# Expert layers with two doubled experts, their order chosen on chip, and three weight places in turn in layer 2

### What does this kernel compute?

```python
N_EXPERTS = N_GROUPS * EXPERTS_PER_GROUP     # 4 * 8
def _hier_moe(x, w_group, b_group, w_router, b_router, w1, w3, w2):
    g_logits = (x @ w_group).astype(jnp.float32) + b_group
    grp = jnp.argmax(g_logits, -1)
    ...
    top_p, top_i = lax.top_k(jax.nn.softmax(e_logits, -1), TOP_K)    # TOP_K = 2
    ...
    def expert_block(args):
        xs, e = args
        return (jax.nn.silu(xs @ w1[e]) * (xs @ w3[e])) @ w2[e]

    yb = lax.map(expert_block, (xb, block_expert))
    y = yb.reshape(-1, d) * row_w[:, None].astype(x.dtype)
    return jax.ops.segment_sum(y, rows, num_segments=t + 1)[:t]
```

### What was edited?

Experts 0 to 5 keep their places. Among experts 6 to 31 the two with most tokens are found on chip; they go to places 10 and 21 and get two blocks each, and the others fill the places left in the order of their numbers. So 34 blocks in 17 pairs always run, with 32 loads of weights; spare blocks are for what is still beyond that (an expert of the first six with over 64 tokens, a third such expert, or one with over 128). SyncE reads the expert of each place from 6 on from a table that VectorE writes. Layer 2 uses its three weight places in turn, and SyncE loads by place instead of by pair. The loops over main pairs are unrolled.

```diff
--- before.py
+++ after.py
@@ -51,10 +51,15 @@
 BLOCKS_PER_EXPERT = -(-SEQ // SLOTS)
 MOST_SPARE = 2 * SEQ // (SLOTS + 1)
 SPARE = MOST_SPARE + MOST_SPARE % 2
-ROWS = (EXPERTS + SPARE) * SLOTS
-PAIRS_MAIN, PAIRS_SPARE = EXPERTS // 2, SPARE // 2
+
+
+FIXED, DOUBLE = 6, (10, 21)
+BLOCKS = EXPERTS + 2 + SPARE
+ROWS = BLOCKS * SLOTS
+PAIRS_MAIN, PAIRS_SPARE = EXPERTS // 2 + 1, SPARE // 2
 PAIRS_ALL = PAIRS_MAIN + PAIRS_SPARE
-BLOCKS = EXPERTS + SPARE
+BLOCK_PLACE = sorted([*range(EXPERTS), *DOUBLE])
+LAST_BLOCK = [max(n for n, p in enumerate(BLOCK_PLACE) if p == q) for q in range(EXPERTS)]
 STEPS = 2 * NT
...
@@ -1129,13 +1139,15 @@
                     (hg_in[3], 16 * G_HEADS), (hg_in[4], 16 * G_HEADS), (ret_in[0], 16 * R_HEADS)]
                 m.past = layer - 1
 
-            def slots(m, i, q, b, early):
+            def slot(m, place):
+
+                return place % m.n_slots, place // m.n_slots + 1
+
+            def spare_slots(m, i, q, b):
 
                 if m.layer == 1:
                     return (2 * b, q + 1), (2 * b + 1, q + 1)
-                if early is not None:
-                    return (((0, 1), (1, 1)), ((2, 1), (0, 2)))[early]
-                return (1, i), (0, i + 1)
+                return (0, i - PAIRS_MAIN + 12), (1, i - PAIRS_MAIN + 12)
 
         moe1 = Moe(1, 256, ("w_gate", "w_up", "w_down"), stream[:, 22528:22528 + 608], 0)
         moe1.gain = gains[:, 2, :]
...
@@ -1210,20 +1222,45 @@
                                   ALU.is_equal).then_inc(spread, 1)
             step(dve.tensor_copy(m.cnt, bank[1][:, NT * EXPERTS:(NT + 1) * EXPERTS]))
 
+
+            some = slice(FIXED, EXPERTS)
+            step(dve.scalar_tensor_tensor(m.one[:, some], m.cnt[:, some], float(SLOTS), m.r_key[:, some], ALU.mult, ALU.add))
+            for n in (1, 0):
+                step(dve.tensor_reduce(m.top[:, n:n + 1], m.one[:, some], AX_X, ALU.max))
+                step(dve.tensor_tensor(m.last[:, n, some], m.one[:, some],
+                                       m.top[:, n:n + 1].to_broadcast([P, EXPERTS - FIXED]), ALU.is_equal))
+                if n:
+                    step(dve.scalar_tensor_tensor(m.one[:, some], m.last[:, n, some], NEG, m.one[:, some], ALU.mult, ALU.add))
+            step(dve.tensor_tensor(m.both, m.last[:, 0, :], m.last[:, 1, :], ALU.add))
+            step(dve.memset(m.one, 1.0))
+            step(dve.tensor_tensor_scan(m.ove, m.one, m.both, 0.0, ALU.mult, ALU.add))
+            step(dve.scalar_tensor_tensor(m.start, m.ove, -float(SLOTS), m.r_first, ALU.mult, ALU.add))
+            for n, at in enumerate((DOUBLE[0], DOUBLE[1] - 1)):
+                step(dve.tensor_scalar(m.ahead[:, n, :], m.start, float(at * SLOTS), 2.0 * SLOTS, ALU.is_ge, ALU.mult))
+            for n in range(2):
+                step(dve.tensor_tensor(m.start, m.start, m.ahead[:, n, :], ALU.add))
+            step(dve.tensor_scalar(m.room, m.both, -1.0, 1.0, ALU.mult, ALU.add))
+            step(dve.tensor_tensor(m.start, m.start, m.room, ALU.mult))
+            for n in range(2):
+                step(dve.scalar_tensor_tensor(m.start, m.last[:, n, :], float((DOUBLE[n] + n) * SLOTS), m.start, ALU.mult, ALU.add))
+            step(dve.tensor_scalar(m.room, m.both, float(SLOTS), float(SLOTS), ALU.mult, ALU.add))
+
             lim = BLOCKS_PER_EXPERT - 1
             step(dve.tensor_tensor(m.cmp, m.cnt.unsqueeze(2).to_broadcast([P, EXPERTS, lim]),
                                    m.r_limit.unsqueeze(1).to_broadcast([P, EXPERTS, lim]), ALU.is_gt))
             step(dve.tensor_reduce(m.nov, m.cmp, AX_X, ALU.add))
-            step(dve.memset(m.one, 1.0))
+            step(dve.tensor_tensor(m.nov, m.nov, m.both, ALU.max))
+            step(dve.tensor_tensor(m.nov, m.nov, m.both, ALU.subtract))
             step(dve.tensor_tensor_scan(m.ove, m.one, m.nov, 0.0, ALU.mult, ALU.add))
 
             step(dve.tensor_tensor(m.dif, m.ove, m.nov, ALU.subtract))
-            step(dve.tensor_scalar(m.dif, m.dif, float(SLOTS), float((EXPERTS - 1) * SLOTS), ALU.mult, ALU.add))
-            step(dve.tensor_tensor(m.dif, m.dif, m.r_first, ALU.subtract))
-            step(dve.tensor_scalar(m.t1, rank, float(SLOTS), None, ALU.is_ge))
+            step(dve.tensor_scalar(m.dif, m.dif, float(SLOTS), float((BLOCKS - SPARE) * SLOTS), ALU.mult, ALU.add))
+            step(dve.tensor_tensor(m.dif, m.dif, m.start, ALU.subtract))
+            step(dve.tensor_tensor(m.dif, m.dif, m.room, ALU.subtract))
+            step(dve.tensor_tensor(m.t1, rank, rows(m.room, EXPERTS), ALU.is_ge))
             step(dve.tensor_tensor(m.t1, m.t1, rows(m.dif, EXPERTS), ALU.mult))
             step(dve.tensor_tensor(m.t1, m.t1, rank, ALU.add))
-            step(dve.tensor_tensor(m.t1, m.t1, rows(m.r_first, EXPERTS), ALU.add))
+            step(dve.tensor_tensor(m.t1, m.t1, rows(m.start, EXPERTS), ALU.add))
             for c, a in enumerate((m.a1, m.a2)):
                 step(dve.tensor_tensor(m.me, m.t1, a, ALU.mult))
                 step(dve.tensor_reduce(m.dest[:, c, :], m.me, AX_X, ALU.add))
@@ -1234,7 +1271,23 @@
             step(dve.tensor_reduce(m.blk[:, 0:SPARE], m.cmb, AX_X, ALU.add))
             step(dve.tensor_scalar(m.blk[:, 0:SPARE], m.blk[:, 0:SPARE], EXPERTS - 1.0, None, ALU.min))
             step(dve.tensor_copy(m.blk[:, SPARE:SPARE + 1], m.ove[:, EXPERTS - 1:EXPERTS]))
-            dve.tensor_copy(m.blk_i[:, 0:SPARE + 1], m.blk[:, 0:SPARE + 1]).then_inc(routed, 1)
+
+            for n in range(2):
+                step(dve.tensor_tensor(m.one, m.last[:, n, :], m.r_first, ALU.mult))
+                step(dve.tensor_reduce(m.top[:, 2 + n:3 + n], m.one, AX_X, ALU.add))
+            step(dve.tensor_tensor(m.top[:, 4:5], m.top[:, 2:3], m.top[:, 3:4], ALU.min))
+            step(dve.tensor_tensor(m.top[:, 5:6], m.top[:, 2:3], m.top[:, 3:4], ALU.max))
+            step(dve.tensor_scalar(m.top[:, 5:6], m.top[:, 5:6], float(SLOTS), None, ALU.subtract))
+            for n in (4, 5):
+                step(dve.tensor_tensor(m.last[:, n - 4, :], m.r_first, m.top[:, n:n + 1].to_broadcast([P, EXPERTS]), ALU.is_ge))
+            step(dve.tensor_tensor(m.both, m.last[:, 0, :], m.last[:, 1, :], ALU.add))
+            step(dve.scalar_tensor_tensor(m.both, m.both, float(SLOTS), m.r_first, ALU.mult, ALU.add))
+            by_place = m.blk[:, SPARE + 1:]
+            for n, p in enumerate(DOUBLE):
+                step(dve.tensor_scalar(by_place[:, p:p + 1], m.top[:, 2 + n:3 + n], 1.0 / SLOTS, None, ALU.mult))
+            for n, (a, b) in enumerate(itertools.pairwise((-1, *DOUBLE, EXPERTS))):
+                step(dve.tensor_scalar(by_place[:, a + 1:b], m.both[:, a + 1 - n:b - n], 1.0 / SLOTS, None, ALU.mult))
+            dve.tensor_copy(m.blk_i, m.blk).then_inc(routed, 1)
             for q in (1, 2):
                 dve.wait_ge(*after(numbered, m.past * 3 + q))
...
@@ -1291,15 +1345,10 @@
             load_gate_up(sp, m, e, slot)
             load_down(sp, m, e, slot)
 
-        def turns(eng, body):
-
-            body(0, 0, 0, 0, False)
-            body(1, 0, 1, 1, False)
-            with eng.Fori(0, PAIRS_MAIN // 2 - 2) as j:
-                body(j * 2 + 2, j + 1, 0, None, False)
-                body(j * 2 + 3, j + 1, 1, None, False)
-            body(PAIRS_MAIN - 2, PAIRS_MAIN // 2 - 1, 0, None, False)
-            body(PAIRS_MAIN - 1, PAIRS_MAIN // 2 - 1, 1, None, True)
+        def turns(body):
+
+            for i in range(PAIRS_MAIN):
+                body(i, i % 2)
 
         def blocks_needed(eng, m):
...
@@ -1310,46 +1359,43 @@
             with eng.Fori(0, PAIRS_SPARE // 2) as j:
                 for b in range(2):
                     with eng.If(need > j * 4 + 2 * b):
-                        body(j * 2 + PAIRS_MAIN + b, j + PAIRS_MAIN // 2, b)
+                        body(j * 2 + PAIRS_MAIN + b, j + EXPERTS // 4, b)
 
         def experts_sp(sp, m):
             ahead = 2 if m.layer == 1 else 1
 
-            def reload(i, moves):
-
-                for s, e, slot in moves:
-                    e = e()
-                    sp.wait_ge(m.gu_done, i * 2 + s + 1)
+            def reload(moves):
+
+                moves = [(n, e(), slot) for n, e, slot in moves]
+                for n, e, slot in moves:
+                    sp.wait_ge(m.gu_done, n)
                     load_gate_up(sp, m, e, slot)
-                for s, e, slot in moves:
-                    e = e()
-                    sp.wait_ge(m.d_done, i * 2 + s + 1)
+                for n, e, slot in moves:
+                    sp.wait_ge(m.d_done, n)
                     load_down(sp, m, e, slot)
 
-            def spare_expert(b):
-                return sp.value_load(m.blk_i[0:1, bass.ds(b, 1)], min_val=0, max_val=EXPERTS - 1)
-
-            def next_spare(i, places):
-                first = (i + ahead) * 2 - EXPERTS
+            def listed_expert(n):
+                return sp.value_load(m.blk_i[0:1, bass.ds(n, 1)], min_val=0, max_val=EXPERTS - 1)
+
+            def place(p):
```

(63 more changed lines are left out.)

### Where does the old version spend its time?

How to read it: one execution, slowest core, us unless ns; L and a number is a source line. 1 busy time by engine, 2 the same in 40 slices (tenths; PEclk the granted TensorE clock), 3 DMA queues, 4 the chain that set the end, 5 groups by cost and what they waited for, 6 DMA issues and landing times. The chain is left out here.

```text
span 2242.6 us, 22709 instructions
## 1 busy us (share of the span) xinstructions
PE 1968.3 (88%) x8452; PEld 1080.9 (48%) x8452; DVE 800.1 (36%) x1497; ACT 392.8 (18%) x676; POOL 135.3 (6%) x136
## 2 busy tenths in 40 slices
PE   7999998877784999999999999999988977877782
PEld 4553335544443565666557776666554322322220
DVE  3426524312115355555554554323243111111015
ACT  2335531000002123222211011111020000000000
POOL 0001010311110000000000000000002101101000
PEclk9999998999997999999999999999989999999996
DMA  8402103699977211111011115222339999999993
GB/s 230 153 33 88 56 1 151 244 420 418 418 324 226 66 47 56 47 56 43 19 65 65 64 46 159 75 75 75 131 132 391 425 427 425 421 422 424 421 404 118
DMA packets 169830, 440.67 MB, mean 197 GB/s; under 512 B 25549, under 2 KB 129741, under 8 KB 143660
## 3 DMA queue, kind: packets, MB, share of 16 engines
q1 hardware_dynamic: 159084, 423.81, 49.5%
q0 software_dynamic: 10560, 16.08, 2.0%
q10 hardware_dynamic: 128, 0.02, 0.0%
HBM read 434.21 MB, written 24.22 MB: 204 GB/s over the span
## 5 line engine op out<-in xcount | busy, mean ns | idle before, releaser
L1431 PE MATMUL bank<-stream,work 128*64 128x256 f32 (+1 forms) x1072 | 385.2, 516 | 92.9 <-DMA stream<-in_w 57.9
L1432 PE MATMUL bank<-stream,work 128*64 128x256 f32 (+1 forms) x1072 | 385.6, 516 | 0.3 <-issue 0.3
L1431 PEld LDWEIGHTS bank<-stream,work 128*64 128x64 f32 x1072 | 149.8, 144 | 284.8 <-issue 147.6
L1592 PE MATMUL bank<-hT,stream 128*128 128x512 f32 x512 | 230.4, 593 | 1.7 <-DVE hT L1016 1.7
L1444 PE MATMUL bank<-stream,work 128*64 128x512 f32 x736 | 167.1, 601 | 41.1 <-DVE work L1538 41.1
L1535 DVE TENSOR_TENSOR work<-bank,work 64x256 f32<-64x256 f32 (+1 forms) x68 | 37.8, 556 | 448.7 <-ACT work L1490 442.3
L1432 PEld LDWEIGHTS bank<-stream,work 128*64 128x64 f32 x1072 | 149.8, 144 | 34.8 <-issue 29.5
L1592 PEld LDWEIGHTS bank<-hT,stream 128*128 128x128 f32 x512 | 93.4, 190 | 99.9 <-issue 98.0
L1490 ACT ACTIVATE work<-bank 64x256 f32<-64x256 f32 (+1 forms) x68 | 33.0, 485 | 506.9 <-PE bank L1432 482.1
L1444 PEld LDWEIGHTS bank<-stream,work 128*64 128x64 f32 x736 | 54.9, 138 | 130.4 <-issue 104.4
L1914 PE MATMUL bank<-stream 128*128 128x256 f32 x480 | 111.4, 379 | 3.3 <-ACT work L1939 3.3
(11 more groups left out here) (377 smaller groups left out, 2585.2 us busy)
## 6 DMA issues: line engine op xcount, KB each, us to landing
stream<-in_w SPq DMA_DIRECT2D x99, 2048.0 KB, 19.4
stream<-in_w_in SPq DMA_DIRECT2D x68, 512.0 KB, 4.2
stream<-in_w_gate SPq DMA_DIRECT2D x34, 1024.0 KB
stream<-in_w_up SPq DMA_DIRECT2D x34, 1024.0 KB
stream<-in_w_down SPq DMA_DIRECT2D x26, 1024.0 KB
stream<-in_w_in SPq DMA_DIRECT2D x16, 1024.0 KB, 5.4
stream<-in_w_out SPq DMA_DIRECT2D x2, 4096.0 KB, 16.1
work<-in_w_down SPq DMA_DIRECT2D x8, 1024.0 KB
```

Of the source, the lines that this page charges most:

```text
L1431: pe.matmul(bank[2 + s][other:other + 64, 0:m.ff], tokens, m.wg[slot][:, k, :], start=k == 0, stop=k == KD - 1)
L1432: last = pe.matmul(bank[2 + s][mine:mine + 64, 0:m.ff], tokens, m.wu[slot][:, k, :], start=k == 0, stop=k == KD - 1)
L1592: last = pe.matmul(bank[4 + c % 2][:, :], w_hg[:, c, k, :], hT[:, k, :], start=k == 0, stop=k == KD - 1)
```

### How fast was the old version?

| what | value |
|---|---|
| median of 3 runs | 2249.36 us (2246.14 to 2252.11) |
| profiled execution, its own time | 2244.45 us |
| its span in the trace | 2242.6 us |
| TensorE busy | 1968.3 us (88%) |
| VectorE busy | 800.1 us (36%) |
| ScalarE busy | 392.8 us (18%) |
| GpSimd busy | 135.3 us (6%) |
| DMA moved | 440.67 MB, mean 197 GB/s |

### What was expected?

Both expert stages were taken to wait for weight loads, by experts loaded and not blocks. Spare pairs -46.7, routing +7.4 and layer 2's end +5 sum to -34 us: about 2216 us, range 2206 to 2238.

### What happened to the run time?

About level: a run takes 0.3% less time than it did.

The changed kernel takes 2241.31 us (median of 8 runs, 2238.36 to 2244.68), the kernel before 2247.78 us beside it. The ratio is 0.997 with an interval of 0.9959 to 0.9981: faster by about 6.5 us, a fifth of the 33 us that were forecast, and outside the forecast range.

What follows compares the result with a forecast made beforehand.

Steps and rivals of the forecast that it cites:

- the likeliest case: Both expert layers: two doubled experts hold all overflow, no spare pair runs; -16.1 and -30.6, together -46.7 us.
- spare pairs in both layers: Strongest way to slower: an overflowing expert among the first six in both layers; about 2258 us, slower given 0.10.
- a spare pair in layer 2 alone: An overflowing expert among the first six, which can't be doubled, in layer 2 only: about 2243 us.
- 2230: Forecast time in us if an overflowing expert is among the first six in layer 1 alone.
- the two extra blocks: Both layers, if spare pairs still run: with the routing, these blocks give about 2258 us; no separate price.
- end term: End of layer 2: last load is one expert, less of the last pair's compute hides under transfers; estimated +5 us.
- The routing in layer 2: Some 37 small VectorE operations ahead of first tokens, 7.4 us, of which about 3.7 us shows per layer.
- The third place: Layer 2: a third weight place keeps transfers going while a doubled expert's blocks need no load; no separate size.

### Why was the prediction wrong, and what of it held?

**The step that failed.** The forecast took it as the likeliest case that the two doubled experts of each layer hold every token beyond an expert's first 64, so that no spare pair of blocks runs in either layer: 46.7 us less for two spare pairs. In layer 1 this held, in layer 2 it did not. The changed kernel stored results for 35 pairs, 17 in layer 1 and 18 in layer 2, and layer 2 still loaded 34 experts' weights. The cause is that one overflowing expert of layer 2 has a number below 6, and these six can't be doubled: with layer 2's experts renumbered by one group, nothing else changed, the kernel took 2216.0 us and not 2241.31, with 34 pairs. The kernel before, renumbered the same way, stayed at 2248.95 us. The reference's own routing agrees: it gives experts 2 and 7 of layer 2 68 tokens each, and no other over 64; in layer 1 experts 8 and 9 have more than 64. So layer 2's doubled blocks went to expert 7 and to one that needed none.

**The times of the cases came out.** The forecast of 2216 us for no spare pair was met at 2216.0 us by that renumbered kernel. Its 2258 us for spare pairs in both layers was met at 2258.19 us, with layer 1's overflowing experts renumbered below 6; its 2243 us for a spare pair in layer 2 alone is the changed kernel, 2241.31 us. (Its terms as stated give 2257 and 2241 us for these two, and 2231 us where it has 2230; a price for the two extra blocks isn't given.) What bounds both layers, the loads, was read rightly: from TensorE's rank sums to the first store of the last pair, layer 1 became 12.95 us shorter, where two loads fell away, and layer 2, with as many loads as before and two more blocks, became 9.3 us longer. Within the changed kernel a spare pair is worth 18.3 us in layer 1 and 24.3 us in layer 2, between a trace with it and one without. The forecast had 16.1 us, and 25.6 us with its end term (30.6 less 5).

**The weight of the cases was wrong.** The page of the kernel before shows one spare pair in each layer, so one or two overflowing blocks. It doesn't show whose. As an estimate, if any expert is as likely, one such expert has a number of 6 or more in 26 of 32 cases, 0.81, and two of them both have it in 26/32·25/31, 0.66. For both layers that is 0.43 to 0.66, and exactly one layer keeps its spare pair in 0.30 to 0.45 of the cases. In the forecast's own prices this gives 2230 or 2243 us. The second case, which is the one that came, makes up half of it, 0.15 to 0.23. Its 2243 us lie within 0.3% of the time before, to which the forecast gave 0.06, and outside the range, which ended at 2238 us.

**The routing in layer 2 was sized too low.** The forecast had 3.7 us for each layer. VectorE's operations did about that: the first tokens came 4.4 us later behind the rank sums in layer 2. But TensorE had nothing else, waited 7.03 us and not 1.93, and started its first products at half the clock, so that the first reload came 7.3 us later, with little left in the queue. With 16 of these operations moved behind the first tokens, layer 2 became 4.0 us shorter, but layer 1 2.2 us longer, and the kernel took 2242.25 us. In layer 1 the net of spare pair and routing, 12.95 us, is close to the 12.4 us of the terms (16.1 less 3.7).

**The end of layer 2.** The forecast had 5 us for compute that no longer hides under transfers. Without a spare pair layer 2 gained 15.0 us from its rank sums to its last pair, of 29.6 us for two loads (2 x 6.29 MB at 425 GB/s). Of the rest 7.1 us is the routing, and 7.5 us are left for the end. There the queue moved 285 GB/s and not 425 in the last 17.2 us before TensorE's last wait for weights, an estimated 5.7 us, and behind that wait it took 2.7 us longer, with more products at the lower clock. So layer 2's terms come to less than forecast in the traces (15.0 against 21.9 us), though the median met the sum. Single executions differ by 5 us in work that the change doesn't touch, so the agreement at 2216 us is good to some 7 us only and in part luck.

**The third place.** The forecast had it keep layer 2's transfers going through a doubled expert's two blocks. With two places, and no spare pair, the kernel took 2230.04 us, 14 us more; but over the doubled experts the queue lost only about 5 us. The larger loss lies earlier, while tokens are routed: an expert less was loaded ahead, about 15 us of loads, of which a part came back later. The kernel before filled three places ahead too, so that part is no gain of this change.

### What carries over to other kernels?

A gain that hangs on the data is two forecasts, a price and a condition. Give the condition its own chance before choosing the likeliest time, and multiply it over the stages that each need it: two layers at 0.66 to 0.81 each make 0.43 to 0.66 for both. Where a stage goes by weight loads, count loads and not blocks. Here 17 us more of TensorE work on weights that were there cost little, while a spare pair with its two loads cost 24.3 us in layer 2, and a delay of 7.3 us ahead of the first reload came back in the layer's length, which grew by 9.3 us.

### What did the runs show of the hardware?

Small VectorE operations cost more than their own time here, where TensorE waited for them with nothing else to do: 4.4 us of later tokens became 7.3 us at the first reload, because after the wait of 7.03 us the first seven pairs of matmuls came about 0.85 us apart and not 0.43 us. Waits of 3.31 and 3.28 us were followed by the lower clock too. Behind a wait of 1.93 us it came once and once not, both in the kernel before: at the start of layer 2 the matmuls stayed 0.43 us apart, at its end they came 0.85 us apart from 0.5 to 3.8 us behind the wait's end. So the length of the wait alone doesn't settle it in these traces.
